# Twenty cast semaphores in place of eight, and the casts of layer 0 begun ahead of the loop over the groups

## The diff under test

Twenty semaphores take the place of the eight, so that a cast waits for the one twenty before it. The 14 casts that stood in the loop over the groups are begun one after the other right after the first six, ahead of the loop. Their order among each other stays.

```diff
         P.extend([("w1", 1, 0), ..., ("w3", 1, 1), ("tsa", 1), ("cast",), ("cast",)])
-        P.extend([("sut",), ("sh0", 0), ("sh0", 1)])
+        P.extend([("cast",)] * 14 + [("sut",), ("sh0", 0), ("sh0", 1)])
         for g in range(8):
...
-        C = [("cast",)] if g < 7 else []
-        return B + A[0] + A[1] + C + A[2] + C + A[3]
+        return B + A[0] + A[1] + A[2] + A[3]
...
     WEIGHTS = 3
+    CASTS = 20
...
-        w.wait_ge(*S["cast%d" % (piece % 8)].at(piece))
+        w.wait_ge(*S["cast%d" % (piece % self.CASTS)].at(piece))
...
-        if n >= 8:
-            w.wait_ge(*S["cast%d" % (n % 8)].at(n - 8))
+        if n >= self.CASTS:
+            w.wait_ge(*S["cast%d" % (n % self.CASTS)].at(n - self.CASTS))
         for c0, c1, src in parts:
-            e.dma_start(out=dst[:, :, c0:c1], in_=src).then_inc(*S["cast%d" % (n % 8)].dma(n))
+            e.dma_start(out=dst[:, :, c0:c1], in_=src).then_inc(*S["cast%d" % (n % self.CASTS)].dma(n))
```

## The computation

```python
# layer 0: diagonal state space layer (64 groups x 16 channels, 64 complex states each)
hn = rmsnorm(x, norm_mix[0])
y, hr, hi = s5_mixer(hn, h0_re, h0_im, ...)       # scan over time, gelu, then:
#   z = gelu(y) @ w_glu; gate_in, gate = split(z); out = gate_in * sigmoid(gate)
x = x + y
x = x + square(relu(rmsnorm(x, norm_ffn[0]) @ w_up[0])) @ w_down[0]
k, v = shared_kv(x, kv_norm, w_kv, k_norm)        # shared by layer 1
# layer 1: sliding window attention (128) with sinks
q = rmsnorm((rmsnorm(x, norm_mix[1]) @ w_q[0]).reshape(...), q_norm[0])
x = x + gqa_sink_attention(q, k, v, ...) @ w_o[0]
x = x + square(relu(rmsnorm(x, norm_ffn[1]) @ w_up[1])) @ w_down[1]
```

## The kernel as it stood

| | |
|---|---|
| median of 3 runs | 3126.98 us (3119.33 to 3287.67) |
| profiled execution | 3115.25 us |
| its span, slowest core (core 4) | 3113.7 us |
| spans of the cores | 3073.2 to 3113.7 us |
| busy: PE, DVE, ACT, POOL | 90%, 40%, 36%, 34% |
| mean granted TensorE clock of core 4 | 0.958 |
| PE busy in the stretch from 0 to 100, 100 to 200, 200 to 300, 300 to 400 us | 40.47, 73.58, 58.36, 74.09 us |

### Its profile

One profiled execution on the slowest core, in us unless ns is written; L12 is line 12 of the kernel. 1 busy time (PEld: TensorE's weight loads), 2 busy tenths in 40 slices (PEclk: granted clock), 3 DMA queues, 4 the chain that ended last, 5 costly groups with the idle time before them and its releaser, 6 DMA issues.

```text
span 3113.7 us, 48867 instructions; the slowest of 8 cores (3073.2 to 3113.7 us)
## 1 busy us (share of the span) xinstructions
PE 2810.4 (90%) x16771; PEld 1417.8 (46%) x16771; DVE 1245.7 (40%) x2170; ACT 1113.4 (36%) x2108; POOL 1052.1 (34%) x1212
## 2 busy tenths in 40 slices
PE   3675799799998999999899899999999999987999
PEld 3563345345444445444344444444444444433453
DVE  5794245443333534311135544444444443432301
ACT  5333432433235232402154544435252625323120
POOL 4452463536344462514120302213130404024140
PEclk9787899999999999999999999999999999998999
DMA  6999878879588987655553435454453535343343
GB/s 129 163 140 172 223 220 220 217 227 244 172 238 213 236 239 212 212 167 185 176 185 121 167 124 188 151 175 154 159 179 127 199 136 189 129 161 96 102 136 139
DMA packets 167645, 546.43 MB, mean 175 GB/s; under 512 B 22156, under 2 KB 90028, under 8 KB 124844
## 3 DMA queue, kind: packets, MB, share of 16 engines
q1 hardware_dynamic: 111516, 497.95, 50.2%
q0 software_dynamic: 51152, 45.09, 12.1%
q10 hardware_dynamic: 4736, 0.26, 0.1%
HBM read 538.99 MB, written 96.14 MB: 204 GB/s over the span
## 4 chain that ended last, share of the span: by engine, by line
PE 76%; DMA 9%; DVE 4%; issue 3%; POOL 3%; ACT 2%; SPq 1%; another core or an unknown queue 1%; DVEq 0%; ACTq 0%; POOLq 0%
PE bank L1367 27%; PE bank L1357 24%; PE bank L1377 6%; PE bank L1388 5%; PE bank L1398 4%; DMA W<-wup 3%; DMA trb<-sTr 2%; PE bank L1348 1%; PE bank L1426 1%; DMA xst<-xp 1%; PE bank L2307 1%; PE bank L1438 1%; DMA HNu<-sU 1%; PE bank L1296 1%; DMA W<-wglu 1%
## 5 line engine op out<-in xcount | busy, mean ns | idle before, releaser
L1357 PE MATMUL bank<-XT,W 128*128 128x512 bf16 x4096 | 951.9, 386 | 61.1 <-DMA W<-wup 20.1
L1367 PE MATMUL bank<-W,Hh 128*128 128x512 bf16 x4096 | 936.1, 381 | 3.3 <-DVE Otok L1882 3.3
L1994 POOL TENSOR_TENSOR Hh<-Hh 128x512 bf16<-128x512 bf16 x512 | 548.3, 1074 | 759.6 <-ACT Hh L1606 758.5
L1357 PEld LDWEIGHTS bank<-XT,W 128*128 128x128 bf16 x4096 | 389.1, 99 | 514.5 <-issue 108.1
L1367 PEld LDWEIGHTS bank<-W,Hh 128*128 128x128 bf16 x4096 | 388.0, 98 | 448.0 <-issue 27.5
L1606 ACT ACTIVATE Hh<-bank 128x512 bf16<-128x512 f32 x512 | 305.5, 597 | 695.7 <-PE bank L1357 693.5
L1866 DVE TENSOR_TENSOR scf<-bank,bias 128x512 f32<-128x512 f32 x248 | 160.0, 685 | 317.4 <-PE bank L1426 314.1
L1665 ACT ACTIVATE exb<-scf 128x512 bf16<-128x512 f32 x248 | 151.4, 626 | 243.6 <-DVE scf L1866 179.2
L1377 PE MATMUL bank<-W,XTg 128*128 128x512 bf16 x1024 | 228.1, 385 | 9.5 <-DMA W<-wglu 4.3
L1916 POOL TENSOR_SCALAR rstd<-ssq 128x1 f32<-128x1 f32 x96 | 24.9, 260 | 566.0 <-ACT HNt L1589 560.9
L1377 PEld LDWEIGHTS bank<-W,XTg 128*128 128x128 bf16 x1024 | 100.6, 99 | 134.9 <-issue 19.1
(11 more groups left out here) (372 smaller groups left out, 3063.6 us busy)
## 6 DMA issues: line engine op xcount, KB each, us to landing
W<-wup SPq DMA_DIRECT2D x128, 1024.0 KB, 7.7
W<-wdn SPq DMA_DIRECT2D x128, 1024.0 KB, 5.0
W<-wglu SPq DMA_DIRECT2D x32, 1024.0 KB, 7.6
W<-wkvq SPq DMA_DIRECT2D x27, 1024.0 KB, 5.0
wyb<-sWy SPq DMA_DIRECT2D x48, 384.0 KB, 9.5
wup<-w_up POOLq DMA_DIRECT2D x16, 1024.0 KB, 55.9
wdn<-w_down POOLq DMA_DIRECT2D x16, 1024.0 KB, 64.8
R<-xp SPq DMA_DIRECT2D x8, 2048.0 KB, 18.9
```

The lines of the kernel that those rows point to most:

```text
L1357: ins = e.matmul(m.banks[b][:, 0:512], lhsT=W[:, kt, (ft % 4) * 128:(ft % 4 + 1) * 128], rhs=m.XT[:, kt, :], start=(kt == 0), stop=(kt == 7))
L1367: ins = e.matmul(m.banks[b][:, 0:512], lhsT=m.Hh[:, ft, r * 128:(r + 1) * 128], rhs=W[:, f, :], start=(ft == 0), stop=(ft == 31))
L1994: e.tensor_tensor(out=m.Hh[:, ft, :], in0=m.Hh[:, ft, :], in1=m.Hh[:, ft, :], op=ALU.mult).then_inc(*S["squared"].up((l, u, ft)))
```

## On the chip

The edit cost 0.81% of the run time.

| | before | after |
|---|---|---|
| median | 3119.33 us (5 runs) | 3152.89 us (5 runs) |
| ratio after to before | | 1.0081, 95% interval 1.0043 to 1.012 |
| slowest core's span, profiled execution | 3113.7 us (core 4) | 3151.3 us (core 3) |
| mean of the spans of the eight cores | 3098.6 us | 3128.4 us |

The ratio leaves out the disturbed executions of both kernels, so it is a little nearer to one than the ratio of the medians; 0.81% of 3119 us is 25 us.

What follows compares the result with a forecast made beforehand. The prediction took a chain passing between GpSimd, VectorE and TensorE, not TensorE alone, as the bound around the change. Gains of 19 + 5 = 24 us less 7 us net 17 us: 3127 - 17 = 3110 us, range 3085 to 3150 us.

Steps and rivals of the forecast that it cites:

- the queue takes all twenty casts: Before the group loop: the 14 casts, 11.6 us, fit into 24.16 us of GpSimd's wait for R, costing nothing there.
- the strongest case for the other side: In the burst: the queue takes some fifteen, GpSimd stands until 143 us, kernel ends near 3150 us; no chance of its own.
- the central case: Whole kernel: 24 us gained less 7 us taken back, net 17 us, 3110 us; chance 0.87 for within 2%.
- the tenth: Whole kernel: the chance of 0.10 given to a time slower by over 2%.
- The gain of 24 us: Around the group loop: 19 us of waits removed plus 5 us of casts off the chain, before anything is taken back.
- 19 us for the waits at casts: In the group loop: GpSimd no longer waits for the cast eight before; 19.04 us of 20.9 us lie on the chain.
- 5 us for casts off the chain: In the group loop: about seven casts of 0.77 us leave the chain, 5 us gained.
- The 7 us taken back for contention: After the loop, over 24 us earlier: more weight loads run beside the casts that are left, costing 7 us.

## Looking back

### Why the prediction was wrong

**That the queue takes all twenty casts: wrong, and the main cause.** The forecast let the 14 casts go out in 11.6 us, in time that GpSimd had idle, and built its 3110 us on that. It kept a full queue as the strongest case for the other side, near 3150 us, the edge of its range. That case is what happened. GpSimd stopped in the burst with 14 or 15 DMAs of 1024 rows out, and each stop ended when an earlier one had landed (139.2 us, on at 139.52 us). It was held for 63.3 us in the mean of the cores, against waits at casts of 12.6 us before. Its first work of the first group, du, began at 147.4 us in the mean, in place of 95.2 us: 52 us late. With the burst kept but eight semaphores, GpSimd was let go 77.4 us later still, and the mean span grew by 70.4 us; with only five casts in the burst, 15 DMAs with those before, there was no stop and no loss (ratio 1.0014, 0.9999 to 1.0029). So the cause of the slowdown is the hold, shown from both sides.

What failed is that the central case rested on a room of twenty for which the trace had no row: it showed at most eight casts outstanding. That should have counted as an open question, not as weak evidence for room. The full queue had no chance of its own; the tenth stood for a time over 2% slower, and 3150 us is not that.

The time named for the full queue, near 3150 us, came close to the measured 3152.89 us partly by luck. Its hold was sized well: until 143 us, 44 us past the need, where it was 146.5 us and 52 us. But it took off 24 us for a gain, and what brought the 52 us down to 29.8 us in the mean of the spans was only in part that gain, as the steps on the gain and on contention below show.

**The gain of 24 us: too large.** It had 19 us for the waits at casts and 5 us for casts off the chain, less 7 us given back. With twenty semaphores and the casts left in the loop, all waits gone, the time did not move: ratio 0.9993 (0.9982 to 1.0004). Two errors were in the term. The 19.9 us came from the profiled core, the slowest; the eight cores waited 0 to 25.9 us, 12.6 us in the mean, and the core that never waited had a span of 3105.7 us, no shorter than the mean of 3098.6 us. And what GpSimd gained was given back in full, not by 7 us: the loop was 8.7 us shorter in the mean and the stretch behind it, up to the first matmul of the MLP's up stage (the first up matmul), 8.4 us longer. On the core with the long wait the last scans came 19.6 us sooner and the first up matmul 4.4 us, since the loads of x ran beside the same casts and landed in 19.6 us, not 11.9 us. In the changed kernel, which also has the casts out of the loop, the loop from the first to the eighth du took 152.8 us in place of 162.9 us: 10.1 us of the 24.

**The 7 us taken back for contention: other in sign.** The forecast let the loop end sooner and the weight loads meet more casts, with the twentieth cast landing near 400 us in both kernels. The loop ended later, and the casts were done sooner: the last one landed at 264.2 + 99.7 = 363.9 us on core 4 before, and at 155.5 + 188.1 = 343.6 us on core 3 after. So the late loop met a quieter DMA behind it. Of the loads of x issued from 240 to 360 us, the median took 10.3 to 17.0 us to land on the cores before, and 5.1 to 9.7 us after; the stretch from the eighth du to the first up matmul took 77.8 us in place of 87.5 us. In the mean, then: 52.2 us late at the first du, 10.1 us made up in the loop and 9.7 us behind it, 32.4 us late at the first up matmul (378.0 against 345.6 us) and 29.8 us at the end.

### What to carry to other kernels

A DMA without a semaphore to wait for can still stop its engine, and everything behind it in program order. Before many GpSimd DMAs are issued in one go, count the rows that will be outstanding (here some 15 x 1024 was the room), and put the rest behind work that others need. A wait that a profile shows on the slowest core should be looked up on all cores. And where the DMA engines have a backlog, taking away a wait on them can move the wait to the next load, as it did here.

### What I had not expected of the hardware

- The hold has no releaser in the profile: it reads "issue", 8.8 to 18.7 us at a time on core 3, while the DMA instruction itself still shows 0.83 us.
- A stopped queue is refilled in steps: after each stop but the last, two DMAs of 1024 rows went out, or four of 512, and landings at 91.1 and 108.8 us on core 3 let none through.
- With the casts nearly alone on the DMA engines, the eight DMAs of w_glu (1024 rows, 0.5 MB written) landed between 73.2 and 139.2 us, 66.0 / 7 = 9.4 us each; the next two, of w_up (1024 rows, 1 MB written), landed by 160.4 us, 21.2 / 2 = 10.6 us each. With the burst and eight semaphores, where the other engines stood longest, it was 40.7 / 4 = 10.2 us for a DMA of w_glu and 81.6 / 7 = 11.7 us for one of w_up on core 5, by the starts of the casts that their landings let go. So, in these few, the rows set the pace more than the bytes, at 153 GB/s in the stretch from 100 to 140 us of the changed kernel.
- With TensorE idle from 100 to 140 us its granted clock stood at 0.50, the lower of its two levels (1.2 GHz), against 0.71 in the mean of that stretch before, on cores 3 and 4.
